# A seventh expert-weight slot in place of the residual rows, which make a round trip through DRAM

**Trace summary.** The page is one execution under the profiler, slowest core; times in us unless marked ns, Lnnn a source line. Parts: engine busy times, 40 slices in busy tenths (PEclk is TensorE's granted clock), DMA queues, the critical chain, the costliest instruction groups (busy, mean ns, idle before and its releaser), DMA issues. The chain is left out here.

```text
span 1116.0 us, 20424 instructions
## 1 busy us (share of the span) xinstructions
PE 972.8 (87%) x7999; PEld 634.6 (57%) x7999; DVE 442.1 (40%) x899; ACT 311.4 (28%) x706; POOL 268.7 (24%) x396
## 2 busy tenths in 40 slices
PE   3899999998999989899899998895699888688766
PEld 0556777776566858787456664454455444344432
DVE  2210000023655257785578760456322222222216
ACT  5100000003573122233467640111123322222222
POOL 6000000231002147700356431000222333233310
PEclk9899999999998899998899998896799988898988
DMA  9995336133800030000744236807499999999945
GB/s 342 373 337 206 139 117 150 31 102 112 285 7 1 1 47 3 3 4 7 189 112 127 82 140 188 327 1 312 155 390 385 394 380 365 387 372 385 376 156 181
DMA packets 86870, 214.01 MB, mean 192 GB/s; under 512 B 31477, under 2 KB 54701, under 8 KB 71086
## 3 DMA queue, kind: packets, MB, share of 16 engines
q1 hardware_dynamic: 73874, 188.93, 48.2%
q0 software_dynamic: 10144, 20.47, 5.9%
q10 hardware_dynamic: 2756, 3.27, 0.8%
HBM read 254.83 MB, written 29.75 MB: 255 GB/s over the span
## 5 line engine op out<-in xcount | busy, mean ns | idle before, releaser
L2282 POOL DMA_INDIRECT ys_dram<-late,ids x49 | 45.3, 924 | 179.1 <-ACT late L2480 176.2
L514 PE MATMUL PS<-hT,wring 128*128 128x288 f32 x256 | 83.5, 408 | 0.0
L515 PE MATMUL PS<-hT,wring 128*128 128x288 f32 x256 | 83.0, 406 | 0.0
L2652 DVE COPY mixT<-PS 128x128 f32<-128x128 f32 x49 | 14.3, 292 | 168.4 <-PE PS L2391 168.4
L2276 POOL DMA_INDIRECT mixT<-h_dram,ids x49 | 46.5, 950 | 118.5 <-DVE ids L2619 97.5
L2372 PE MATMUL PS<-ring,mixT 128*64 128x256 f32 x304 | 70.9, 387 | 2.6 <-DVE mixT L2638 2.1
L2373 PE MATMUL PS<-ring,mixT 128*64 128x256 f32 x304 | 71.0, 387 | 0.0
L2306 PE MATMUL PS<-late,mixT 128*128 128x512 f32 x128 | 60.4, 634 | 1.7 <-PEq L2700 1.7
L2372 PEld LDWEIGHTS PS<-ring,mixT 128*64 128x64 f32 x304 | 42.3, 141 | 31.9 <-issue 11.6
L2479 ACT COPY late<-PS 64x512 f32<-64x512 f32 x49 | 28.3, 578 | 109.1 <-PE PS L2408 73.0
L565 POOL DMA_DIRECT2D late<-in_cache_cmp_k_dram x32 | 17.2, 537 | 172.3 <-issue 172.3
(11 more groups left out here) (539 smaller groups left out, 2170.7 us busy)
## 6 DMA issues: line engine op xcount, KB each, us to landing
ring<-in_expert_w_gate_dram SPq DMA_DIRECT2D x25, 1024.0 KB
ring<-in_expert_w_up_dram SPq DMA_DIRECT2D x25, 1024.0 KB
ring<-in_expert_w_down_dram SPq DMA_DIRECT2D x25, 1024.0 KB
late<-in_w_ada_dram SPq DMA_DIRECT2D x8, 2048.0 KB
late<-in_expert_w_gate_dram SPq DMA_DIRECT2D x8, 1024.0 KB
late<-in_expert_w_up_dram SPq DMA_DIRECT2D x8, 1024.0 KB
late<-in_expert_w_down_dram SPq DMA_DIRECT2D x8, 1024.0 KB
mod_r<-in_expert_w_gate_dram SPq DMA_DIRECT2D x8, 1024.0 KB
```

Source lines behind the costliest of these rows:

```text
L514: MM(PS[:, b, 0:HALF], lhs, hT[:, k, 0:HALF], **s)
L515: last = MM(PS[:, b + 1, 0:HALF], lhs, hT[:, k, HALF:NTOK], **s)
L2282: pool.indirect_dma_start(m.ys_dram.ap(), bass.IndirectOffsetOnAxis(ap=ids[:, 1, j:j + 1], axis=0), yr[:, n % 2, :], None, bounds_check=LA ...
```

**Timings so far.**

| what | value |
|---|---|
| median of 3 runs | 1119.78 us (1115.73 to 1122.12) |
| the profiled execution's own time | 1117.61 us |
| its span in the trace | 1116.0 us |
| TensorE busy | 972.8 us (87% of the span) |
| VectorE busy | 442.1 us (40%) |
| ScalarE busy | 311.4 us (28%) |
| GpSimd busy | 268.7 us (24%) |
| queue of the weights (q1): moved, share of 16 DMA engines | 188.93 MB, 48.2% |
| stage of the change | from about 677 us to the end |

**Reference program.**

```python
def finish_layer(x, o_nsa, o_dn, g1, sh2, sc2, g2, lp):
    x = x + g1 * (jnp.concatenate([o_nsa, o_dn], axis=-1) @ lp['w_out'])
    return x + g2 * hier_moe(modulate(x, lp['norm_ffn_g'], sh2, sc2), lp)

def hier_moe(h, lp):                       # 32 experts, two of them for each token
    ...
    gates = jnp.sum(jax.nn.one_hot(eid, N_EXPERTS, dtype=F32) * (wg * pe)[..., None], axis=1)
    y = jnp.zeros_like(x)
    for e in range(N_EXPERTS):
        he = jax.nn.silu(x @ lp['w_gate'][e]) * (x @ lp['w_up'][e])
        y = y + gates[:, e:e + 1] * (he @ lp['w_down'][e])

y_prompt = rmsnorm(xp, final_norm_g)       # and y_sample likewise
```

**Patch.** The ring gets a seventh slot. Its gate and up matrices lie where `x2` lay, its down matrix in the columns of `late` that held the scatter buffers `yr`, which move to the upper half of `mixT`. After the residual is formed and squared, ScalarE's queue writes `x2` to DRAM (five transfers, 2.25 MB), ahead of the writes of `h2`. Base tile 6 is loaded before the expert tiles begin; its down matrix waits for the end of the routing (`te_ok`), as its place is scratch until then. Once the tile that last used ring slot 0 is done, the rows are read back into that slot as `x2f`, and the final stage works on them there. The overflow tiles' places in the order follow from the number of slots. Apart from that, the modulation row of the prompt is now loaded first, then the input rows with a semaphore for each row tile, then the sample group's modulation rows, which only the fifth row tile waits for; before, the first residual waited for all of them.

```diff
-RING = 6
+RING = 7
...
-    x_in, mod_in, rw_in, ... = sem("r_x_in"), sem("r_mod_in"), sem("r_rw_in"), ...
+    x_in = [sem(f"r_x_in{i}") for i in range(TILES)]
+    mod_in, mods_in, rw_in, ... = sem("r_mod_in"), sem("r_mods_in"), sem("r_rw_in"), ...
...
-        slots = [m.ring[:, x] for x in range(3)] + [m.late[:, 0:SLOT], modr[:, :], m.h2x[:, :]]
-        yr = m.late[R, SLOT:SLOT + 2 * D].rearrange("p (s n) -> p s n", s=2)
+        slots = [slot_parts(a) for a in [m.ring[:, x] for x in range(3)] + [m.late[:, 0:SLOT], modr[:, :], m.h2x[:, :]]]
+        x2w = m.x2[:, :, :].rearrange("p i n -> p (i n)")[:, 0:2 * KD * DE].rearrange("p (v k n) -> p v k n", v=2, n=DE)
+        slots.append((x2w[:, 0], x2w[:, 1], m.late[:, SLOT:SLOT + 2 * D].rearrange("p (c n) -> p c n", n=D)))
+        x2f = m.ring[:, 0, 0:TILES * D].rearrange("p (i n) -> p i n", n=D)
...
+        yr = spare[Q, D:3 * D].rearrange("p (s n) -> p s n", s=2)
...
+                if late:
+                    sp.wait_ge(te_ok, 1)
                 sp.dma_start(wd, t["expert_w_down"][0, e].rearrange("(p c) n -> p c n", c=DC)).then_inc(done, 16)
 
+            sp.dma_start(mod[:, 0].rearrange("p a d -> p (a d)"), m.mod_dram.ap()[0, 2 * D:5 * D].partition_broadcast(P)).then_inc(mod_in, 16)
             for i in range(PT):
-                sp.dma_start(m.x2[:, i, :], t["x_prompt"][0, i * P:(i + 1) * P, :]).then_inc(x_in, 16)
-            sp.dma_start(m.x2[0:NB * TS, PT, :], t["x_sample"].rearrange("b j d -> (b j) d")).then_inc(x_in, 16)
-            spread_rows(sp, m, mod, 2, 3, mod_in)
+                sp.dma_start(m.x2[:, i, :], t["x_prompt"][0, i * P:(i + 1) * P, :]).then_inc(x_in[i], 16)
+            sp.dma_start(m.x2[0:NB * TS, PT, :], t["x_sample"].rearrange("b j d -> (b j) d")).then_inc(x_in[PT], 16)
+            for b in range(NB):
+                sp.dma_start(mod[b * TS:(b + 1) * TS, 1].rearrange("p a d -> p (a d)"),
+                             m.mod_dram.ap()[1 + b, 2 * D:5 * D].partition_broadcast(TS)).then_inc(mods_in, 16)
...
             load_base(5)
+            sp.wait_ge(x2_out, 16 * TILES)
+            load_base(6, late=True)
...
             sp.wait_ge(dn_ps, NT - RING + 1)
+            for i in range(TILES):
+                sp.dma_start(x2f[0:ROWS[i], i, :], m.x2_dram.ap()[i * P:i * P + ROWS[i], :]).then_inc(x2_back, 16)
+            sp.wait_ge(dn_ps, NT - RING + 2)
             spread_rows(sp, m, mod_f, 5, 1, f_in)
...
             for i in range(TILES):
                 r = ROWS[i]
+                act.dma_start(m.x2_dram.ap()[i * P:i * P + r, :], m.x2[0:r, i, :]).then_inc(x2_out, 16)
+            for i in range(TILES):
+                r = ROWS[i]
                 act.wait_ge(h_ok, i + 1)
                 act.dma_start(m.h2_dram.ap()[i * P:i * P + r, :], h2[0:r, i, :]).then_inc(h_out, 16)
...
-            dve.wait_ge(x_in, 16 * TILES)
-            dve.wait_ge(mod_in, 16 * SPREAD_DMAS)
+            dve.wait_ge(mod_in, 16)
             for i in range(TILES):
+                dve.wait_ge(x_in[i], 16)
+                if i == PT:
+                    dve.wait_ge(mods_in, 16 * NB)
                 residual(i)
...
+            dve.wait_ge(x2_back, 16 * TILES)
             dve.wait_ge(f_in, 16 * (SPREAD_DMAS + 1))
             for i in range(TILES):
                 add(i)                     # works on x2f in place of m.x2, as do the squares, scale and the output
```

More of the change, by code:

```diff
@@ L2125, in stage_moe @@
     XR = 3
-    x_in, mod_in, rw_in, rw_ok, split_ok, h_out = sem("r_x_in"), sem("r_mod_in"), sem("r_rw_in"), sem("r_rw_ok"), sem("r_split_ok"), sem("r_h_out")
+    x_in = [sem(f"r_x_in{i}") for i in range(TILES)]
+    mod_in, mods_in, rw_in, rw_ok, split_ok, h_out = sem("r_mod_in"), sem("r_mods_in"), sem("r_rw_in"), sem("r_rw_ok"), sem("r_split_ok"), sem("r_h_out")
     y_ps, x2_ok, sq_ok, rt_ok, h_ok, hT_ps, hT_ok, lg_ps = [sem("r_" + x) for x in ("y_ps", "x2_ok", "sq_ok", "rt_ok", "h_ok", "hT_ps", "hT_ok", "lg_ps")]
@@ L2132, in stage_moe @@
     t_ps, t_ok, gu_ps, silu_ok, he_ok, h_ps, heT_ok, dn_ps, yr_ok = [sem("e_" + x) for x in ("t_ps", "t_ok", "gu_ps", "silu_ok", "he_ok", "h_ps", "heT_ok", "dn_ps", "yr_ok")]
+    x2_out, x2_back = sem("r_x2_out"), sem("f_x2_back")
     f_in, row_in = sem("f_in"), [sem(f"f_row_in{i}") for i in range(TILES)]
@@ L2195, in _, with load_base @@
         def _(sp):
-            def load_base(n):
+            def load_base(n, late=False):
                 e, done = ORDER[n][1], bw_in[n % RING]
-                wg, wu, wd = slot_parts(slots[n % RING])
+                wg, wu, wd = slots[n % RING]
                 sp.dma_start(wg, t["expert_w_gate"][0, e].rearrange("(p k) n -> p k n", k=KD)).then_inc(done, 16)
                 sp.dma_start(wu, t["expert_w_up"][0, e].rearrange("(p k) n -> p k n", k=KD)).then_inc(done, 16)
+                if late:
+                    sp.wait_ge(te_ok, 1)
                 sp.dma_start(wd, t["expert_w_down"][0, e].rearrange("(p c) n -> p c n", c=DC)).then_inc(done, 16)
+            sp.dma_start(mod[:, 0].rearrange("p a d -> p (a d)"), m.mod_dram.ap()[0, 2 * D:5 * D].partition_broadcast(P)).then_inc(mod_in, 16)
             for i in range(PT):
-                sp.dma_start(m.x2[:, i, :], t["x_prompt"][0, i * P:(i + 1) * P, :]).then_inc(x_in, 16)
-            sp.dma_start(m.x2[0:NB * TS, PT, :], t["x_sample"].rearrange("b j d -> (b j) d")).then_inc(x_in, 16)
-            spread_rows(sp, m, mod, 2, 3, mod_in)
+                sp.dma_start(m.x2[:, i, :], t["x_prompt"][0, i * P:(i + 1) * P, :]).then_inc(x_in[i], 16)
[3 more added lines that the diff above has]
+                             m.mod_dram.ap()[1 + b, 2 * D:5 * D].partition_broadcast(TS)).then_inc(mods_in, 16)
             for n in range(3):
@@ L2242, in _ @@
                 to_out = outs[0][0, i * P:(i + 1) * P, :] if i < PT else outs[1].rearrange("b j d -> (b j) d")
-                sp.dma_start(to_out, m.x2[0:ROWS[i], i, :]).then_inc(out_done, 16)
+                sp.dma_start(to_out, x2f[0:ROWS[i], i, :]).then_inc(out_done, 16)
             sp.wait_ge(out_done, 16 * TILES)
@@ L2401, in down_products @@
                     pe.wait_ge(put_ok, 1)
-                wd = slot_parts(slots[n % RING])[2]
+                wd = slots[n % RING][2]
                 def products():
@@ L2500, in _ @@
                 act.wait_ge(a_ok, i + 1)
-                nc.scalar.activation(junk[0:r, :], m.x2[0:r, i, :], ACT.Square, accum_out=ssq[0:r, 0, i:i + 1]).then_inc(sq, 1)
+                nc.scalar.activation(junk[0:r, :], x2f[0:r, i, :], ACT.Square, accum_out=ssq[0:r, 0, i:i + 1]).then_inc(sq, 1)
                 act.wait_ge(sq, i + 1)
@@ L2666, in add @@
                 link(V.tensor_tensor(moved[0:r, i % 2, :], PS[0:r, b:b + 2, :].rearrange("p b n -> p (b n)"), mod_f[0:r, v, 0, :], ALU.mult))
-                V.tensor_tensor(m.x2[0:r, i, :], m.x2[0:r, i, :], moved[0:r, i % 2, :], ALU.add).then_inc(a_ok, 1)
+                V.tensor_tensor(x2f[0:r, i, :], x2f[0:r, i, :], moved[0:r, i % 2, :], ALU.add).then_inc(a_ok, 1)
             def scale(i):
@@ L2672, in scale @@
                 link(V.reciprocal(ssq[0:r, 2, i:i + 1], ssq[0:r, 1, i:i + 1]))
-                V.scalar_tensor_tensor(out=m.x2[0:r, i, :], in0=m.x2[0:r, i, :], scalar=ssq[0:r, 2, i:i + 1], in1=fg[0:r, :], op0=ALU.mult, op1=ALU.mult).then_inc(o_ok, 1)
+                V.scalar_tensor_tensor(out=x2f[0:r, i, :], in0=x2f[0:r, i, :], scalar=ssq[0:r, 2, i:i + 1], in1=fg[0:r, :], op0=ALU.mult, op1=ALU.mult).then_inc(o_ok, 1)
+            dve.wait_ge(x2_back, 16 * TILES)
             dve.wait_ge(f_in, 16 * (SPREAD_DMAS + 1))
@@ L2713, in build @@
         m.gate_dram = nc.dram_tensor("gate_dram", [NB * TS, 24], F32)
+        m.x2_dram = nc.dram_tensor("x2_dram", [NTOK, D], F32)
         m.h2_dram = nc.dram_tensor("h2_dram", [NTOK + NT, D], F32)
```

**Predicted.** The prediction took TensorE's idle gap as the limit at the stage's start and full DMA engines (380 GB/s) in the expert tiles. It summed -3.5 - 6.5 + 1.5 = -8.5 us to 1111 us, 8 times in 10 between 1103 and 1119 us.

**Effect.** The kernel needs nearly the same time, 0.34% less.

The change made the kernel a little faster: 1116.24 us (median of 20 runs) against 1120.29 us of before (20 runs on the same chips), a ratio of 0.9966 with a 95% interval of 0.9954 to 0.9979. That is about 4 us, less than half of the 8.5 us predicted, and still inside the predicted range. The profiled execution took 1115.16 us with a span of 1113.3 us.

The account below looks back on a forecast made before the run.

Parts of the forecast that it names:

- The wait at the start: Start of the last stage: loading the prompt's modulation row first closes TensorE's 3.8 us idle gap, about -3.5 us.
- The seventh slot: Expert tiles: 3.1 MB of weights moved into free DMA time before them, 8.3 us off the full stretch; counted -6.5 us.
- The first gather: Before the expert tiles: the 3.0 us gather gets company and takes perhaps 4 us longer, of which +1.5 us counts.
- The round trip: Residual's write and read, 2.4 MB each way, 6.2 us of DMA: write uses free time before tiles, read fits behind last weights.
- The strongest way to the slower side: Gathers pace tiles, slot gives nothing; write and read cost 6 us each, less 3.5: about 1128 us; slower by over 0.5%: 0.09.

**Why the prediction missed: the gain is at the start, and the seventh slot gave nothing that shows.**

**Main cause.** The 4 us come from the first loads, and the seventh slot with the residual's round trip takes part of that gain away. With the new order of the first loads alone the kernel took 1112.06 us, 0.9940 of before (0.9925 to 0.9955); with the slot and the round trip alone it took 1120.79 us, 1.0011 of before (0.9995 to 1.0027); both together gave 0.9966. By these ratios the start gives 6.7 us where 3.5 us were forecast, and the slot with all that comes with it costs about 3 us on top of the new order, where it was to give 5.0 us (1.2 us in the kernel that has it alone; both figures to within about 2 us). The two errors have opposite signs, so that the time still fell into the stated range is luck.

**The wait at the start, forecast as 3.5 us: right place, too small.** Before, the first residual waited 19.6 us for modulation rows. The prediction counted only the gap of 3.8 us in which TensorE had no work meanwhile, and was right that the rest of the wait lay beside the projections. It counted nothing for the work behind the gap. With the new order of the first loads alone the projections took 71.30 us instead of 78.06 us. Of these 6.8 us, 3.83 us were the gap, 1.1 us the turning of the first rows behind it (1.97 to 0.87 us in the whole change), and 1.87 us the projection after that (15.60 to 13.73 us). Before, TensorE's granted clock was 1.00 from 703 to 708 us, the gap followed, and from 712 to 714 us the clock was 0.50, from 714 to 718 us 0.57, and only then 1.00 again; without the gap it was 1.00 from 703 to 751 us. The Trainium skill, TensorE: Matmul & The Clock Gate (What's actually happening), says that idleness drops the array from 2.4 to 1.2 GHz and that activity releases it; this trace agrees, by those rows. In the whole change the section shrank by 7.34 us; the other 0.55 us lie in the first two projections, which took as long as before with the new order alone.

**The seventh slot, forecast as 6.5 us: this step failed.** It held that full DMA engines pace the tiles, that TensorE follows them as far as it waits for weights, and that its gather waits stay beside that. Its premise on weights came true: the 11.4 us wait group for weights fell to nothing. The time did not follow. In the profiles the tiles became 4.12 us shorter, and part of that seems to be only the weights that arrived during the longer first gather: with the loads of the last two slots held back behind that gather, the tiles were 1.2 us shorter than before, and the kernel took 0.9934 of before, 0.7 us less than with the new order of the loads alone, which is within the uncertainty of about 2 us. DMA engines that are full do not show that their rate is what the tiles wait for. What paces them next is a loop: the result of a tile is copied, its scatter goes out on GpSimd, and only behind it the gather of a later tile, which takes 7.7 to 8.9 us among the weights. Between the new order of the loads alone and the whole change, TensorE's waits for weights fell from 7.3 us to nothing, and its waits for gathers behind the first rose from 9.3 to 14.8 us. With a fourth gather buffer and seven slots the later gather waits vanished, waits for weights came back with 10.7 us, and the kernel took 1110.50 us, 0.9928 of before (0.9915 to 0.9941). With the same buffer and six slots it took 1112.09 us, 0.9944, the same as without that buffer: TensorE then waited 15.9 us for weights. So the two limits lie close together. Even slot and buffer together are not clearly faster than the new order of the loads alone, as their intervals overlap. The overflow tiles' places move with the number of slots; no run changed them alone.

**The first gather, forecast as 4 us longer of which 1.5 us count: right size, its price probably too low.** It grew from 2.99 to 8.03 us, as the loads of the sixth and seventh slots now run beside it at a DMA share of 1.00. The prediction named the write of the residual and the seventh slot's load as the company. The write's part is indirect: it holds up the write of the normalised rows behind it, and the sixth slot's load, which waits for these, starts 30.7 us behind the last projection instead of 24.8 us; SyncE's wait for these rows was 15.6 us with the new order of the loads alone and 21.4 us with the slot and the round trip alone. The discount said that a later start of the tiles matters little while the DMA engines stay busy. With the two loads held back until the first gather was through, it took 3.13 us and the kernel 1110.94 us, 0.9934 of before, about 3.6 us below the change, give or take 2 us; in the one profile, gather and tiles together were 2.0 us shorter. So by the times 1.5 us was too little, though barely beyond their uncertainty. The Trainium skill, DMA: Bandwidth & Descriptors (Queues, rings and completion order), says that each DMA engine takes turns between the queues it has work for; that fits a gather that gets longer beside weights on another queue, and the size is these runs'.

**The round trip, forecast as free on its way back: not contradicted.** The final stage shows no wait for the read. The write did not delay the first gather's start, as the time from the last projection to it stayed at 32.6 us (32.5 before); GpSimd's last wait ahead of it was for the row numbers from the routing. The section after the last scatter is 1.1 us longer; no run isolated whether the read has a part in that.

**The strongest way to the slower side** held that gathers pace the tiles, so that the slot gives nothing, and that write and read each cost 6 us. It named the pacing by gathers rightly. The write did hold up the normalised rows by 5.9 us, but the first gather started no later for it, and the gain at the start was put too small. By the times the terms are about -6.7 us for the new order of the loads, -0.7 us for slot and round trip with the first gather undisturbed, and +3.6 us for the disturbed gather, against the forecast -3.5, -6.5 and +1.5 us. What stays open is why waits for VectorE's copies in the tiles rose with the change (the group in overflow tiles from 4.2 to 11.4 us); the kernel with the new loads alone has 13.2 us of them, so the slot is not needed for it.

**What to carry to other kernels.**

Before adding a prefetch slot, ask what the consumer waits for next once weights are early: full DMA engines and a wait list with weights on it do not make the DMA rate the limit if a gather loop of nearly the same length runs beside it. A prefetch that fills free DMA time just ahead of a small transfer that everything waits for should be held back behind that transfer. Look also at what else waits for the queue on which a new write is put: here a load that waited for the rows behind that write came 5.9 us later. A short idle gap of TensorE can cost about twice its length where the clock falls with it, so count the slower work behind it too.

**What the runs showed that was not expected.**

A gap of 3.83 us cost 6.8 us with what followed. A gather of 64 rows took about 3 us with the DMA engines nearly idle (3.13 us at a share of 0.19) and 7 to 9 us among weight transfers, the same range in every kernel. And with the lead of the gathers lengthened at seven slots, TensorE's busy time in the tiles rose by 4.1 us for about the same products, which gave part of the gain back; why is not shown.
